# One decoder layer on eight cores: the last square's probabilities scaled on GpSimd, the MLP's rows turned by quarters, the last square's parts ahead of the last weights, three stores

### Which function is being tuned?

```python
a = rms_norm(h, norm_mix_pre); proj = a @ w_in          # queries, keys, values, gates
# 8 heads of sparse attention: compressed blocks + 8 selected blocks of 64 keys + window of 512
imp = einsum(p_cmp, overlap); sel_idx = top_k(score, 8)
o_nsa = g0 * o_cmp + g1 * selected_attention(...) + g2 * banded_attention(window=512)
# 8 heads with a window of 128 and sinks
mix = concatenate([o_nsa, o_swa]) @ w_out
h = h + rms_norm(mix, norm_mix_post)
m = rms_norm(h, norm_mlp_pre)
u = square(relu(m @ w_up))                              # 4096 wide
h = h + rms_norm(u @ w_down, norm_mlp_post)
```

### Which lines change?

Four edits, and a new table that moves the order of the attention part.

1. The last square's four heads are scaled by GpSimd as well, singly, on the semaphore of the other blocks. VectorE's `scale_last` goes. The plan may now give low parts to VectorE (`w_lo`), but the list of those is empty, as all ten early ones are in `BY_POOL`; GpSimd keeps them as `pool_lo`.
2. The rows for the MLP are turned in four banks of 256 columns (`m_bank`), and `m_hi` and `m_lo` are made in four instructions of 256 columns each; `yg` is one half ahead of the root's reciprocal and `diag`, and two quarters behind. U0 waits for a quarter at a time.
3. u(7) is turned after D6's first pair, and its parts are made ahead of pair 87 on ScalarE and VectorE.
4. The output is scaled and stored in three parts: 512, 256 and 256 columns.

```diff
-        SCALES = [(b, None) for b in range(LAST - 1)] + [(LAST - 1, j) for j in range(HPG)]
+        SCALES = [(b, None) for b in range(LAST - 1)] + [(b, j) for b in (LAST - 1, LAST) for j in range(HPG)]
...
-            return SCALED_END[b] + (HPG - 1 if b == LAST - 1 else 0)
+            return SCALED_END[b] + (HPG - 1) * (b - LAST + 2 if b >= LAST - 1 else 0)
...
-            later = {"turn_keys": -286, "keys_hi": -59, "keys_lo": -24, "scores": -177, "weigh": -152, "hi": 26, "post": -143, "project": -136, "out_copy": 352,
+            later = {"turn_keys": -180, "keys_hi": -838, "keys_lo": -53, "scores": -258, "weigh": -164, "hi": 115, "post": -108, "project": -130, "out_copy": -244,
...
-                for c in range(2):
+                for q in range(4):
                     if part:
-                        pe.wait_ge(s_yg, c + 1)
+                        pe.wait_ge(s_yg, max(2, q + 1))
                         pe.wait_ge(s_dg, 1)
-                    for j in range(4):
-                        last = pe.matmul(pt[c][:, j * P:(j + 1) * P], src[:, (4 * c + j) * P:(4 * c + j + 1) * P], diagonal[:],
-                                         start=(part == 0 and j == 0), stop=(part == 1 and j == 3))
+                    for j in range(2):
+                        last = pe.matmul(m_bank[q][:, j * P:(j + 1) * P], src[:, (2 * q + j) * P:(2 * q + j + 1) * P], diagonal[:],
+                                         start=(part == 0 and j == 0), stop=(part == 1 and j == 1))
...
-                        if j == 0 and k % 4 == 0:
-                            pe.wait_ge(s_ml, k // 4 + 1)
+                        if j == 0 and k % 2 == 0:
+                            pe.wait_ge(s_ml, k // 2 + 1)
...
-                            if j == 6 and f == 1:
+                            if j == 6 and f == 0:
                                 turn_u(7)
...
-                    if p == 2 and name == "D6":
+                    if p == 3 and name == "D5":
                         turned_u_lo(7)
...
-            def scale_last(j):
-                kind, g = BLOCKS[LAST]
-                dve.wait_ge(s_post, posted(LAST, j))
-                at, pr = (g * HPG + j) * 3 + 1, prob[kind, g][j][:]
-                TS(pr, pr, rgate[:, LAST, j:j + 1], gate[:, at:at + 1], ALU.mult, ALU.mult).then_inc(s_pl, 1)
...
-            for c in range(2):
-                dve.wait_ge(s_ss, c + 1)
-                if c == 0:
-                    first_half(0)
-                TT(yg[:, half[c]], bank(c), gg[:, half[c]], ALU.mult).then_inc(s_yg, 1)
+            dve.wait_ge(s_ss, 1)
+            first_half(0)
+            TT(yg[:, half[0]], bank(0), gg[:, half[0]], ALU.mult).then_inc(s_yg, 2)
             row_rstd(0)
             TS(diag[:], ident[:], stat[:, 0:1], None, ALU.mult).then_inc(s_dg, 1)
...
-            for c in range(2):
-                STT(y[:, half[c]], y[:, half[c]], stat[:, 2:3], h[:, half[c]], ALU.mult, ALU.add).then_inc(s_o, 1)
+            for cols in STORED:
+                STT(y[:, cols], y[:, cols], stat[:, 2:3], h[:, cols], ALU.mult, ALU.add).then_inc(s_o, 1)
```

More of the change, by code:

```diff
@@ L325, in layer @@
         pt, ob = [bank(4), bank(5)], [bank(6), bank(7)]
+        m_bank = [bank(4 + q, 2 * P) for q in range(4)]
         sums = bank(SUMS_BANK)
@@ L489, in needs @@
                     i = EARLY.index(n)
-                    return [("w_lo", EARLY[i - FEW])] if i >= FEW else []
+                    return [low(EARLY[i - FEW])] if i >= FEW else []
                 if what == "gain_product":
@@ L508, in needs @@
                     return out
-                if what == "scale_last":
-                    return [("post", (LAST, n))]
                 if what == "turn":
                     b = step_b[n]
-                    return [("scale_last", HPG - 1) if b == LAST else ("scale", (b, HPG - 1 if b == LAST - 1 else None))] + ([("lo", TURN_BEFORE[n])] if TURN_BEFORE[n] is not None else [("take", len(ITEMS) - 1)] if n >= LAST_STEPS else [])
+                    return [("scale", (b, HPG - 1 if b >= LAST - 1 else None))] + ([("lo", TURN_BEFORE[n])] if TURN_BEFORE[n] is not None else [("take", len(ITEMS) - 1)] if n >= LAST_STEPS else [])
                 if what == "hi":
@@ L555, in cost @@
                     return 680 if n < 8 else 915
-                return {"scale_last": 780, "gain_product": 2400, "turn_keys": 430, "keys_hi": 600, "keys_lo": 660, "piece": 1440, "a_hi": 1600, "a_lo": 540, "load": 1500, "w_hi": 1000, "w_lo": 2400, "turn": 430, "weigh": 430,
+                return {"gain_product": 2400, "turn_keys": 430, "keys_hi": 600, "keys_lo": 660, "piece": 1440, "a_hi": 1600, "a_lo": 540, "load": 1500, "w_hi": 1000, "w_lo": 1200, "pool_lo": 2400, "turn": 430, "weigh": 430,
                         "hi": 490, "lo": 605, "out_copy": 760, "out_mix": 870, "out_hi": 410, "out_lo": 740}[what]
             def shared(what, n):
-                return what == "w_lo" or what == "post" and n[1] in (1, 2, 5, 6, 10) and BLOCKS[n[0]][0] != "sel"
+                return what in ("w_lo", "scale_last") or what == "post" and n[1] in (1, 2, 5, 6, 10) and BLOCKS[n[0]][0] != "sel"
             free_shared = [0.0]
@@ L1197, in _ @@
             root(0)
-            for c in range(2):
-                act.wait_ge(s_mt, c + 1)
-                copy(m_hi[:, 4 * c:4 * c + 4, :].rearrange("p k q -> p (k q)"), pt[c]).then_inc(s_mh, 1)
+            for q in range(4):
+                act.wait_ge(s_mt, q + 1)
+                copy(m_hi[:, 2 * q:2 * q + 2, :].rearrange("p k q -> p (k q)"), m_bank[q]).then_inc(s_mh, 1)
             for m in range(PAIR_MLP + N_EARLY, PAIR_MLP + N_AHEAD):
```

50 lines of the change are left out of this document (26 added, 24 removed).

### Where does the old version spend its time?

How to read it: one execution, slowest core, us unless ns; L and a number is a source line. 1 busy time by engine, 2 the same in 40 slices (tenths; PEclk the granted TensorE clock), 3 DMA queues, 4 the chain that set the end, 5 groups by cost and what they waited for, 6 DMA issues and landing times.

```text
span 285.3 us, 4185 instructions; the slowest of 8 cores (281.3 to 285.3 us)
## 1 busy us (share of the span) xinstructions
PE 262.8 (92%) x1497; PEld 222.3 (78%) x1497; DVE 215.4 (75%) x344; ACT 187.4 (66%) x303; POOL 70.1 (25%) x54
## 2 busy tenths in 40 slices
PE   0899899999999999999989999699999999999882
PEld 0688769989988999977868775688788888888661
DVE  1799989980658677778988854688999997778723
ACT  3889670610966687557989782459988867767701
POOL 0000120000000503078973069642205302011000
PEclk9999999999999999999999999799999999999979
DMA  7999991467485300000889933759999999999501
GB/s 220 270 327 294 330 292 59 162 175 200 135 284 213 128 0 3 0 2 0 233 241 310 330 140 113 199 182 238 292 311 345 333 329 332 304 317 331 209 0 74
DMA packets 17444, 58.90 MB, mean 206 GB/s; under 512 B 2576, under 2 KB 3088, under 8 KB 17296
## 3 DMA queue, kind: packets, MB, share of 16 engines
q1 hardware_dynamic: 17280, 58.50, 65.5%
q10 hardware_dynamic: 144, 0.14, 0.4%
HBM read 58.11 MB, written 0.52 MB: 206 GB/s over the span
## 4 chain that ended last, share of the span: by engine, by line
PE 46%; DVE 25%; DMA 20%; ACT 4%; issue 3%; SPq 1%; DVEq 0%; ACTq 0%
DVE w_lo L1255 16%; DMA raw<-weights 15%; PE psum L701 6%; PE psum L703 6%; PE psum L702 6%; PE psum L786 5%; PE psum L927 4%; DMA raw<-xT 4%; PE psum L903 3%; PE psum L904 3%; PE psum L955 2%; PE psum L943 2%; PE psum L944 2%; ACT w_hi L1031 2%; PE psum L706 1%
## 5 line engine op out<-in xcount | busy, mean ns | idle before, releaser
L1255 DVE TENSOR_TENSOR w_lo<-raw,w_hi 128x1024 fp32r<-128x1024 f32 (+1 forms) x74 | 90.9, 1268 | 12.6 <-ACT w_hi L1031 12.0
L1031 ACT ACTIVATE w_hi<-raw 128x1024 fp32r<-128x1024 f32 (+1 forms) x84 | 86.1, 1057 | 17.6 <-DMA raw<-weights 14.2
L701 PE MATMUL psum<-w_hi,x_parts 128*128 128x256 f32 (+1 forms) x136 | 40.8, 300 | 0.5 <-DVE w_lo L1255 0.5
L703 PE MATMUL psum<-w_lo,x_parts 128*128 128x256 f32 (+1 forms) x136 | 40.1, 295 | 0.0
L702 PE MATMUL psum<-w_hi,x_parts 128*128 128x256 f32 (+1 forms) x136 | 40.1, 295 | 0.0
L714 PE MATMUL psum<-x_parts,w_hi 128*128 128x512 f32 x64 | 22.2, 439 | 8.6 <-ACT w_hi L1031 7.5
L1605 POOL TENSOR_TENSOR u<-r 128x512 f32<-128x512 f32 x8 | 14.7, 1839 | 60.9 <-ACT r L1227 60.9
L701 PE MATMUL psum<-w_hi,u_hi 128*128 128x512 f32 x64 | 26.5, 414 | 2.4 <-DVE u_lo L1515 2.4
L701 PEld LDWEIGHTS psum<-w_hi,x_parts 128*128 128x128 f32 x136 | 25.9, 190 | 1.9 <-DVE w_lo L1255 0.7
L702 PEld LDWEIGHTS psum<-w_hi,x_parts 128*128 128x128 f32 x136 | 25.9, 191 | 0.8
L703 PEld LDWEIGHTS psum<-w_lo,x_parts 128*128 128x128 f32 x136 | 25.9, 190 | 0.6
(11 more groups left out here) (182 smaller groups left out, 539.2 us busy)
## 6 DMA issues: line engine op xcount, KB each, us to landing
raw<-weights SPq DMA_DIRECT2D x87, 512.0 KB, 9.3
raw<-xT SPq DMA_DIRECT2D x8, 512.0 KB, 13.8
raw<-w SPq DMA_DIRECT2D x8, 512.0 KB, 5.7
gain<-gains SPq DMA_DIRECT2D x1, 1024.0 KB, 7.9
t_d<-consts SPq DMA_DIRECT2D x1, 512.0 KB, 3.5
x_res<-x_own SPq DMA_DIRECT2D x1, 512.0 KB, 16.5
gain_out<-gains SPq DMA_DIRECT2D x1, 512.0 KB, 18.0
out<-y SPq DMA_DIRECT2D x2, 256.0 KB, 2.1
```

Source lines behind the costliest of these rows:

```text
L701: pe.matmul(dst, a_hi, hi, start=first, stop=False)
L703: return pe.matmul(dst, a_hi, lo, start=False, stop=last)
L1031: copy = lambda dst, src, **kw: act.activation(dst, src, ACT.Copy, **kw)
L1255: TT(w_lo[PLACE[m]][:].rearrange("p a c -> p (a c)")[:, at:], raw[RAW_SLOT[RAW_NO["w", m]]][:, at:], f32(w_hi[PLACE[m]][:]).rearrange("p a ...
```

### What were the times without the change?

| what | value |
|---|---|
| runs | 285.7 and 286.36 us, median 286.03 us |
| the profiled execution, whole | 287.23 us |
| its slowest core (5), first to last instruction | 285.3 us |
| the other cores | 281.3 to 282.2 us, core 2 285.2 us |
| TensorE, VectorE, ScalarE, GpSimd busy | 262.8, 215.4, 187.4, 70.1 us |
| DMA | 58.9 MB, mean 206 GB/s |

### What was expected?

TensorE and the weight stream bound the MLP, after delays including `diag`. On core 2 the stream gains 3.8 us, TensorE 4.2; with u(7) ahead of pair 87, D7 starts 4.9 earlier: 286.03 less 4.9 gives 281.1, range 279.2 to 285.3.

### Faster or slower?

The edit saved 1.5% of the run time.

The changed kernel takes 281.33 us (median of 11 runs, 280.48 to 284.63) against 286.25 us for the kernel before on the same chip (10 runs, 285.65 to 287.07): a ratio of 0.985, 95% interval 0.982 to 0.989. It is 4.9 us faster, which lies within the 2% that this measurement takes for no change. 281.1 was predicted, within 279.2 to 285.3.

The account below looks back on a forecast made before the run.

Parts of the forecast that it names:

- the contention of `diag`: VectorE's small scaling meets GpSimd's low parts; with low parts 25 to 28 moved ahead, 0.3 us, gaining 2.15 on core 2.
- New order: Attention work before the last square, reordered to keep TensorE full: 0.5 us gained, bounds 3.7 lost to 0.9 gained.
- last square: Its four scalings move from VectorE to GpSimd, removing TensorE's 0.67 wait: 0.7 us gained, bounds 0 and 1.0.
- Quarters: MLP row turning: `diag` starts 0.25 us earlier and U0's 0.6 wait for `m_lo` goes; bounds -0.4 to 0.9.
- The two streams: On core 2 the weight stream moves 3.8 us earlier and TensorE's work 4.2.
- u(7): Its parts wait for pair 86, not 87; D7 starts 4.9 us earlier on core 2; this part alone 0 to 2.1.
- Stores: Three output stores at the end: last scaling about 0.1 us later, last store half as large; taken as 0, bounds ±0.4.
- A: Rival: DMA bounds from 200 us on, the weight stream does not move, only the tail's 1.3 us remains: 284.7; chance 0.11.
- B: Rival: the new order costs TensorE 0.3 us at each of six heads instead of gaining 0.5: 283.4; chance 0.15.
- C: Rival: more comes back, the last core comes out like core 6: 279.8, or 279; chance 0.24.
- D: Rival: GpSimd becomes the bound, 2.4 us per scaling, TensorE waits at the last square: 289.3; chance 0.04.
- The signs: `diag` 0.3 everywhere, no VectorE scaling, no last-square wait, D7's wait under 0.5, slowest core within 1.5 us of median.

### Why the prediction came out as it did, by its own steps

- **What bounds the kernel, and the contention of `diag`.** Right, and shown three times: taken away (0.28 or 0.29 on all cores), put back (0.39 to 2.35, each length the rest of a low part), and taken away alone from the kernel before. What the prediction says of TensorE's waits behind the last square, "There are three places", is not right: D0's wait for `u_lo` (0.56 on core 2) and the one at D6 stood in the same trace. That the slowest core nearly always pays in full is not borne out either: with the order put back the last core's `diag` took 1.45, while the core that paid 2.35 was not last. The rule of the Trainium skill that was cited for it ("SBUF — State Buffer", section "Who interferes with whom") agrees with these rows.
- **New order, 0.5, and last square, 0.7.** Together 1.2 predicted, 1.7 measured. The last square is right (0.67, with the wait back when undone); the order was under-sized: 0.7 up to the projection, and 0.3 behind it. That the turn of the last square would find its probabilities ready was right: TensorE does not wait there.
- **Quarters.** 0.85 predicted on TensorE (0.25 + 0.6), 1.1 measured up to U0. The term for the wait was too small: U0 comes 0.85 sooner behind the start of the turning, not 0.6, since it starts 1.78 behind it, inside the 2.02 drawn for the turning. So core 2 gained 4.9 up to U0, where 4.2 was summed.
- **The two streams.** Here a step is missing. The prediction had TensorE gain 0.4 more than the weights and took this for free until the tail. VectorE's `u_lo` stands in the stream's queue, so the difference came back at the next place where TensorE needs it: D0's wait grew from 0.53 with halves to 0.91 with quarters, and on core 2 from 0.56 before to 0.89. The sum did not show it since the errors of the two steps above have the other sign.
- **u(7).** Pair 86's `w_hi` on core 2 was to come at 266.0 and came at 262.82, and D7 did not wait there at all:

```profile
262.82 1.06 ACT L1031 ACTIVATE w_hi<-raw 128x1024 fp32r<-128x1024 f32 x1 [0.69 <-DMA raw<-weights]
```

  It came 7.0 earlier than before: 1.0 from an earlier start, 4.9 up to U0, and 1.1 behind it. The stream's gain was put at 3.8 and was 6.0. The last 1.1 lies within the scatter between cores: from U0 to pair 86 it is 83.3 to 85.1 us on the cores before and 83.0 to 85.5 in the changed kernel, 1.1 shorter on core 2 and 1.8 longer on core 3. So the prediction's words that the stream runs the same once VectorE has begun with low part 30 fit the rows; what was left out is that cores differ by 2 us there, and why they do I can't say. D7's wait fell to 0.51 on core 3 and 0.63 at most, against the 0.5 that was to show the step right. The edit's own worth, 1.3 if the stream did not move, was only 0.3 to 0.9 in the changed kernel on other chips, and is not settled alone.
- **Stores, 0 with bounds of 0.4.** Missed: 0.3 to 0.4 lost per core, near the upper bound. An estimate from the Trainium skill's page on DMA ("DMA: Bandwidth & Descriptors", section "Anatomy of one DMA — SWDGE (gpsimd) path"), stated beside the sum, made it 0.3 gained; its figures are for transfers issued by GpSimd, and these stores are issued by SyncE. The measurement decides: such a store landed in 2.25 us on the mean, where each of two of 256 KB takes 2.14.
- **The rivals.** A is out: `w_hi` of pair 86 came 7.0 us earlier on core 2, and 4.7 earlier on core 5. B is out: the piece up to the projection became 0.7 shorter. C came half true: every core is like core 6 or better up to U0, but the time stayed at 281.3 on that chip, since the last core is now the one that starts late or gets its last weights late. Core 2 went from 285.2 to 277.9, core 3 came last with 281.2. D's mechanism exists, and doubling the scalings brings it about.
- **The signs.** `diag`, the scalings and the turn of the last square came out as the prediction asks. Two signs did not: D7 waited up to 0.63 and not under 0.5, and the slowest core was to lie within 1.5 of the median core, but lay 2.7 above it in the profiled execution and 0.4 to 4.9 in the eleven runs.

281.1 against 281.33 is thus partly luck: up to U0 0.7 more was gained than summed, and D0, the stores and another core's lateness took it back. Core 2, on which the sum was made, came out at 277.9 and not 280.3; core 3, which started 0.7 later than core 2 had and has its waits at D0, D6 and D7, took its place.

### What carries over to other kernels?

A small instruction on one engine can inherit the whole length of a large one on another. It shows as the same instruction with different lengths on different cores, and with eight cores the slowest one sets the time; move the large ones so that the small one on the critical path meets none of them. What is gained on the engine that waits must also be gained on the stream that feeds it, or it comes back at their next meeting, so after each gain look for the next wait, here a `u_lo` queued one pair too late. A transfer cut in two for its shorter end has to be measured for its landing.

### What did the runs show of the hardware that was not expected?

- A store of 128 KB does not land sooner than one of 256 KB: 2.25 us on the mean of 72 cores with three stores, 2.26 for the larger store beside them, 2.14 where there are only two of 256 KB. Single cores reach 2.8 and 2.9.
- A 128 x 128 scaling that meets a GpSimd subtraction ends with it: on the eight cores of the experiment that puts `xg` and `gg` back, 0.04 to 0.08 us behind its end.
- With no contention, eight cores run the 91 us from `z_q` to U0 in times that agree within 0.04 to 0.06 us in each of the changed kernel's three profiles; what is left of the spread is in the first and the last two pieces.
- The same wait does not always cost clock. With each scaling made twice core 0 waited 2.00 at the first turn and core 1 2.02; the granted clock from 154 to 160 us was 1.00 on core 0 and 0.83 on core 1. Core 0 fell to the lower level behind its second wait, and they lost 2.0 and 2.1 us beyond their waits.
